# Transformer block on 8 cores: masked score product moved one round back, gate weight loads moved into later rounds, small work moved to other banks and engines

## What was changed

Six things are done together.
- The masked product of a tile (the second half of `outputs`, now `masked`) is issued one round later, between the q and the k projection; the rest of `outputs` is `crossed`. The back transposes follow the masked product.
- The two gate_a loads leave the place before round 0 and are issued by GpSimd in rounds 8 and 9.
- Small work goes from the score bank (4) to the state product's bank (7), the weight folds start a round earlier, and the coefficient transposes come last, in round 16.
- Three of the norm's small operations go from VectorE to GpSimd (`norm_small`), and the root is taken of var + EPS/f^2, so that the later product with f falls away.
- VectorE's reciprocal of the root is put between the first and the second operation of the rope.
- The coefficients' sums and products (`finalize` on VectorE in round 8) go to GpSimd in rounds 3, 5, 7 and 9 (`coefs`).

```diff
 (gpsimd)
-            q.wait_ge(sem["pe_g"], NT)
-            for g in range(2):
-                load(gate_a[g], slab(win_d, 2560 + g * 1024), f"ga{g}")
             def state(T):
                 q.wait_ge(sem["act_kv"], T + 1)
-                q.wait_ge(sem["pe_o"], T)
-                if T:
-                    q.wait_ge(sem["dve_gn"], 3 * T)
+                if T >= 2:
+                    q.wait_ge(sem["pe_o"], T)
...
+            def norm_small(T):
+                q.wait_ge(sem["dve_bn"], 2 * T + 2)
+                eng.tensor_tensor(out=gva[:], in0=gmv[:, :, 1], in1=ct[:, CT_E + 4 * T:CT_E + 4 * T + 4],
+                                  op=ALU.add).then_inc(sem["pool_gn"], 1)
+                eng.tensor_scalar(out=nmu[:], in0=gmv[:, :, 0], scalar1=-1.0, scalar2=1.0, op0=ALU.mult,
+                                  op1=ALU.mult).then_inc(sem["pool_gn"], 1)
+                if T >= 2:
+                    q.wait_ge(sem["act_on"], T - 1)
+                q.wait_ge(sem["act_gsq"], T + 1)
+                q.wait_ge(sem["pool_gn"], 3 * T + 2)
+                q.wait_ge(sem["dve_gn"], T + 1)
+                eng.tensor_tensor(out=gnb[:, T % 2, :], in0=nmu[:], in1=grs[:, T % 2, :], op=ALU.mult).then_inc(sem["pool_gn"], 1)
...
             for t in range(NT):
+                if t >= 2:
+                    norm_small(t - 2)
                 q.wait_ge(sem["dve_rope"], t + 1)
...
                 eng.tensor_tensor(out=rot[t % 2][:], in0=t1[t % 2][:], in1=t2[t % 2][:], op=ALU.add).then_inc(sem["pool_rope"], 1)
                 if t:
                     state(t - 1)
+                coefs(t)
                 if t < 6:
                     q.wait_ge(sem["pe_ada"], 5 + t)
                     ada_load(6 + t)
...
+                elif t in (8, 9):
+                    q.wait_ge(sem["pe_g"], NT)
+                    load(gate_a[t - 8], slab(win_d, 2560 + (t - 8) * 1024), f"ga{t - 8}")
+            norm_small(NT - 2)
 (tensor)
             for i in range(NT + 1):
-                if i >= 3:
-                    back_T(i - 3, 4)
                 if i < NT:
...
                     proj(q_s, i, 0)
+                if i >= 2:
+                    masked(i - 2)
+                if i >= 3:
+                    back_T(i - 3, 4)
+                if i < NT:
                     proj(k_s, i, 1).then_inc(sem["pe_qk"], 1)
...
-                if i:
-                    if i < NT:
-                        scores(i - 1)
-                        outputs(i - 1)
+                if i and i < NT:
+                    scores(i - 1)
+                    crossed(i - 1)
 (vector)
+            def root_r(T):
+                q.wait_ge(sem["act_gsq"], T + 1)
+                if T >= 2:
+                    q.wait_ge(sem["act_on"], T - 1)
+                eng.reciprocal(out=grs[:, T % 2, :], in_=gsq[:]).then_inc(sem["dve_gn"], 1)
             def rope(t):
...
                                   in1=cos_t[:, t, :].unsqueeze(1).broadcast_to([128, 16, 64]), op=ALU.mult)
+                if t >= 2:
+                    root_r(t - 2)
                 sb_ = sin_t[:, t, :].unsqueeze(1).broadcast_to([128, 8, 64])
...
             for i in range(NT + 1):
+                if i >= 2:
+                    norm_stats(i - 2)
                 if i >= 3:
                     out_evac(i - 3, 4)
-                if i == 8:
-                    finalize()
-                if i >= 2:
-                    norm_stats(i - 2)
-                    norm_scale(i - 2)
+                if i == NT:
+                    root_r(NT - 2)
```

More of the change, by code:

```diff
@@ L25 @@
 CF_N = 192
-CT_DV, CT_F, CT_F2 = 0, 64, 128
-CT_N = 192
+CT_DV, CT_E = 0, 64
+CT_N = 128
 CB_IDENT, CB_POOLA = 0, 128
@@ L48, in _consts @@
             ct[:, CT_DV + 4 * t + h] = gam[h] ** (-e)
-            ct[:, CT_F + 4 * t + h] = f
-            ct[:, CT_F2 + 4 * t + h] = f * f
+            ct[:, CT_E + 4 * t + h] = EPS / (f * f)
         j = il[:, None]; i = il[None, :]
@@ L92 @@
     "pe_qk dve_rope pool_rope pe_qkT act_qkT act_mod pe_v act_v pe_s dve_s pe_o pe_kv act_kv pool_S pool_R "
-    "dve_bn act_gsq dve_gn act_on pe_oT dve_ro dve_fin pe_fin act_crow pe_fold act_fold "
+    "dve_bn pool_gn dve_gn act_gsq act_on pe_oT dve_ro pool_fin pe_fin act_crow pe_fold act_fold "
     "pe_gate pe_br pe_y pe_h2 pe_f1 act_esc act_ysq act_yrt act_relu act_h2 act_fsq act_frt "
@@ L160, in build @@
         gva = take("gva", [128, 4], F32, 32)
+        nmu = take("nmu", [128, 4], F32, 32)
         gsq = take("gsq", [128, 4], F32, 32)
-        grc = take("grc", [128, 4], F32, 32)
         grs = take("grs", [128, 2, 4], F32, 32)
@@ new lines, in coefs @@
+            def coefs(t):
+                if t == 3:
+                    q.wait_ge(sem["act_mod"], 2)
+                    eng.tensor_tensor(out=cmc[:], in0=modcol(2), in1=cc[:, CC_ADAB + 16:CC_ADAB + 24], op=ALU.add).then_inc(sem["pool_fin"], 1)
+                    q.wait_ge(sem["pool_fin"], 1)
+                    eng.tensor_tensor(out=cmc[:], in0=cmc[:], in1=cc[:, CC_GQM:CC_GQM + 8], op=ALU.mult).then_inc(sem["pool_fin"], 1)
+                elif t == 5:
+                    q.wait_ge(sem["act_mod"], 4)
+                    eng.tensor_tensor(out=sf[:], in0=modcol(3), in1=cc[:, CC_ADAB + 24:CC_ADAB + 32], op=ALU.add).then_inc(sem["pool_fin"], 1)
+                elif t == 7:
+                    q.wait_ge(sem["act_mod"], 6)
+                    eng.tensor_scalar(out=af[:], in0=modcol(4), scalar1=1.0, scalar2=1.0, op0=ALU.add,
+                                      op1=ALU.mult).then_inc(sem["pool_fin"], 1)
+                    q.wait_ge(sem["pool_fin"], 4)
+                    eng.tensor_tensor(out=af[:], in0=af[:], in1=cc[:, CC_ADAB + 32:CC_ADAB + 40], op=ALU.add).then_inc(sem["pool_fin"], 1)
+                    q.wait_ge(sem["pool_fin"], 5)
+                    eng.tensor_tensor(out=af[:], in0=af[:], in1=cc[:, CC_GPF:CC_GPF + 8], op=ALU.mult).then_inc(sem["pool_fin"], 1)
+                elif t == 9:
+                    q.wait_ge(sem["act_mod"], 8)
+                    eng.tensor_tensor(out=cfc[:], in0=modcol(5), in1=cc[:, CC_ADAB + 40:CC_ADAB + 48], op=ALU.add).then_inc(sem["pool_fin"], 1)
+                    q.wait_ge(sem["pool_fin"], 7)
+                    eng.tensor_tensor(out=cfc[:], in0=cfc[:], in1=cc[:, CC_GQF:CC_GQF + 8], op=ALU.mult).then_inc(sem["pool_fin"], 1)
@@ L459, in pool_program @@
+            q.wait_ge(sem["tabs"], 32)
             for t in range(NT):
+                if t >= 2:
+                    norm_small(t - 2)
                 q.wait_ge(sem["dve_rope"], t + 1)
@@ L495, in pool_program @@
             w1_load(7)
+            norm_small(NT - 1)
             q.wait_ge(sem["pe_gate"], 16)
@@ L629, in scores @@
                 q.wait_ge(sem["act_qkT"], T + 1)
+                q.wait_ge(sem["dve_hT"], NT)
                 q.wait_ge(sem["dve_s"], T)
@@ L633, in scores @@
                     q.wait_ge(sem["dve_ro"], T - 1)
[L634 to L639, removed]
                 for hh in range(4):
@@ L643, in scores, with crossed @@
                 ins.then_inc(sem["pe_s"], 1)
-            def outputs(T):
+            def crossed(T):
                 b_o = 5 + T % 2
@@ L658, in outputs @@
                 if T < NT - 1:
-                    q.wait_ge(sem["act_kv"], T)
+                    if T < 7:
+                        q.wait_ge(sem["act_mod"], T + 2)
+                    else:
+                        q.wait_ge(sem["act_fold"], T - 6)
                     for hh in range(4):
@@ L664, in outputs, with masked @@
                     ins.then_inc(sem["pe_kv"], 1)
+            def masked(T):
+                b_o = 5 + T % 2
+                q.wait_ge(sem["act_v"], T + 1)
                 q.wait_ge(sem["dve_s"], T + 1)
@@ L677, in back_T @@
                 else:
-                    q.wait_ge(sem["act_kv"], NT - 1)
+                    q.wait_ge(sem["act_crow"], 1)
                     q.wait_ge(sem["dve_ro"], T)
@@ L682, in small_work @@
             def small_work(i):
-                q.wait_ge(sem["dve_s"], max(i - 1, 0))
-                if i >= 3:
-                    q.wait_ge(sem["dve_ro"], i - 2)
-                if i == 1:
+                if i == 0:
+                    q.wait_ge(sem["dve_mod"], 2)
+                elif i == 1:
                     q.wait_ge(sem["act_mod"], 1)
+                else:
+                    q.wait_ge(sem["act_kv"], i - 1)
                 if i < 8:
[L690 to L696, removed]
+                    ada_slab(4 + i, 7)
+                elif i < 16:
+                    n = i - 8
                     q.wait_ge(sem["wbp"], 16)
                     q.wait_ge(sem["dve_pw"], 1)
-                    eng.matmul(ps[:, 4, :], lhsT=poolw[:, n // 2, :], rhs=wbp_r[:, n, :], start=True, stop=True).then_inc(sem["pe_fold"], 1)
+                    eng.matmul(ps[:, 7, :], lhsT=poolw[:, n // 2, :], rhs=wbp_r[:, n, :], start=True, stop=True).then_inc(sem["pe_fold"], 1)
+                else:
+                    q.wait_ge(sem["pool_fin"], 8)
```

(26 more changed lines are left out.)

## The computation

```python
mod = silu(c) @ ada_w + ada_b                 # six vectors: shift, scale, gate of mixer and of MLP
h = rmsnorm(x, mix_pre_g) * (1 + sc_m) + sh_m
u, q, k, v, g, gate_logits = split(h @ w_in)  # 512 | 512 | 512 | 512 | 512 | 2048 columns
y_pool = pool_branch(u) @ w_branch_pool
# retention, 4 heads of 128, chunks of 64 (the kernel takes two chunks, 128 tokens, as a tile):
#   q, k rotated by rope; scores = (q k^T) * decay mask; o = scores v + q state
#   state = state * decay + k^T v
#   o_norm = (o - mean(o)) * rsqrt(var(o) + EPS) per head;  y_ret = (silu(g) * o_norm) @ w_branch_ret
merged = sigmoid(gate0) * y_pool + sigmoid(gate1) * y_ret
x = x + gt_m * rmsnorm(merged @ w_out, mix_post_g)
h = rmsnorm(x, ffn_pre_g) * (1 + sc_f) + sh_f
x = x + gt_f * rmsnorm(square(relu(h @ w_ff1)) @ w_ff2, ffn_post_g)
```

## The kernel as it stood

| | us |
|---|---|
| median of 3 runs | 950.87 (950.39 to 1076.37) |
| profiled execution, own time | 951.73 |
| its span, slowest core (core 1) | 950.2 |
| spans of the other cores | 938.6 to 950.1 |
| TensorE busy | 879.7 (93%) |
| VectorE busy | 423.6 (45%) |
| ScalarE busy | 374.6 (39%) |
| GpSimd busy | 124.8 (13%) |

### One profiled run, no edit

The page is one execution under the profiler, slowest core; times in us unless marked ns, Lnnn a source line. Parts: engine busy times, 40 slices in busy tenths (PEclk is TensorE's granted clock), DMA queues, the critical chain, the costliest instruction groups (busy, mean ns, idle before and its releaser), DMA issues.

```text
span 950.2 us, 13907 instructions; the slowest of 8 cores (938.6 to 950.2 us)
## 1 busy us (share of the span) xinstructions
PE 879.7 (93%) x4930; PEld 425.5 (45%) x4930; DVE 423.6 (45%) x847; ACT 374.6 (39%) x698; POOL 124.8 (13%) x106
## 2 busy tenths in 40 slices
PE   2489978889989999999999999999999999999996
PEld 1255435445544444444444444444444444444442
DVE  1267545677744445555544513443243333243122
ACT  3352344446662355774633313234132332233101
POOL 3241043646630000000010000000000000000000
PEclk9999998999999999999999999999999999999999
DMA  9999896760087328652199981300222001310021
GB/s 174 224 231 157 113 131 101 125 134 1 2 145 122 67 67 174 181 133 90 67 153 198 209 216 67 110 2 1 89 100 78 1 24 67 110 45 1 1 89 68
DMA packets 53029, 96.63 MB, mean 102 GB/s; under 512 B 2768, under 2 KB 34912, under 8 KB 52960
## 3 DMA queue, kind: packets, MB, share of 16 engines
q0 software_dynamic: 37520, 42.99, 31.0%
q1 hardware_dynamic: 15440, 52.74, 16.2%
HBM read 121.93 MB, written 16.79 MB: 146 GB/s over the span
## 4 chain that ended last, share of the span: by engine, by line
PE 76%; DMA 9%; DVE 8%; issue 3%; ACT 2%; POOL 1%; SPq 0%; DVEq 0%; ACTq 0%; POOLq 0%
PE ps L813 23%; PE ps L849 20%; PE ps L745 10%; PE ps L767 5%; PE ps L756 5%; PE ps L613 3%; DMA adaA<-ada_w 3%; PE ps L833 3%; DMA ada_s<-ada_w 3%; PE ps L558 2%; DMA xf<-x 2%; PE ps L591 2%; PE ps L547 2%; DVE t L1192 1%; DMA stE<-x1d 1%
## 5 line engine op out<-in xcount | busy, mean ns | idle before, releaser
L849 PE MATMUL ps<-w,hidden 128*128 128x512 bf16 x896 | 195.2, 379 | 0.9 <-DVE tmp L1267 0.9
L813 PE MATMUL ps<-h2T,w 128*128 128x512 bf16 x768 | 166.2, 379 | 0.0
L1325 DVE TENSOR_TENSOR hidden<-relu 128x512 bf16<-128x512 f32 x128 | 87.8, 691 | 108.2 <-ACT relu L1044 108.2
L849 PEld LDWEIGHTS ps<-w,hidden 128*128 128x128 bf16 x896 | 87.3, 98 | 104.9 <-issue 1.1
L1044 ACT ACTIVATE relu<-ps 128x512 f32<-128x512 f32 x128 | 76.5, 598 | 137.5 <-PE ps L813 126.4
L813 PEld LDWEIGHTS ps<-h2T,w 128*128 128x128 bf16 x768 | 75.1, 98 | 90.6
L973 ACT ACTIVATE junk<-ps 128x1024 bf16<-128x1024 f32 x32 | 32.8, 1024 | 189.7 <-PE ps L849 120.7
L1262 DVE RECIPROCAL stat<-stat 128x1 f32<-128x1 f32 x32 | 5.2, 163 | 198.6 <-ACT stat L976 198.6
L1001 ACT ACTIVATE esc<-ps,cc 128x512 f32<-128x512 f32 x64 | 42.3, 687 | 51.5 <-PE ps L745 51.3
L745 PE MATMUL ps<-hT,gate_b 128*128 128x512 bf16 x256 | 60.5, 379 | 1.3 <-DVE esc L1293 1.3
L745 PE MATMUL ps<-hT,gate_a 128*128 128x512 bf16 x256 | 60.5, 379 | 0.4 <-DVE esc L1293 0.4
(11 more groups left out here) (164 smaller groups left out, 1067.3 us busy)
## 6 DMA issues: line engine op xcount, KB each, us to landing
w<-w_ff POOLq DMA_DIRECT2D x16, 1024.0 KB, 17.5
xs<-x1d SPq DMA_DIRECT2D x24, 512.0 KB, 4.0
xf<-x SPq DMA_DIRECT2D x16, 512.0 KB, 9.4
xs<-x SPq DMA_DIRECT2D x16, 512.0 KB, 4.4
x1d<-xs SPq DMA_DIRECT2D x16, 512.0 KB, 2.8
out<-xs SPq DMA_DIRECT2D x16, 512.0 KB, 2.9
ada_s<-ada_w POOLq DMA_DIRECT2D x4, 1024.0 KB, 22.3
adaA<-ada_w POOLq DMA_DIRECT2D x4, 1024.0 KB, 13.7
```

What stands on the lines that cost most here:

```text
L813: ins = eng.matmul(ps[:, 4 + f % 2, :], lhsT=w1[s_][:, k, fo:fo + 128], rhs=h_t[:, k, :], start=k == 0, stop=k == 7)
L849: ins = eng.matmul(ps[:, yb + half, :], lhsT=hidden[f // 8][:, f % 8, tl * 128:(tl + 1) * 128], rhs=w2[s_][:, f % 4, half * 512:(half + 1) ...
L1325: eng.tensor_tensor(out=hidden[f // 8][:, f % 8, :], in0=relu_sc[min(b, 1)][f % 2][:], in1=relu_sc[min(b, 1)][f % 2][:], op=ALU.mult).then ...
```

## Forecast, written ahead of the run

TensorE was taken to bound the kernel. About 12 us from the slab load wait, its slow clock and the coefficients, 1 us from the rounds and zero at the stage's end made 951 less 13, 938 us; range 927 to 947.

## On the chip

Run time stayed within half a per cent, down by 0.38%.

The changed kernel takes 949.25 us against 952.78 us before: ratio 0.9962, 95% interval [0.9949, 0.9975]. That is 3.6 us faster, where 13 were forecast (938 us, range 927 to 947).

The account below looks back on a forecast made before the run.

Parts of the forecast that it names:

- waiting for the mask: Retention rounds: TensorE's masked product no longer waits for VectorE's mask, 0.7 us a round, not counted as shortening the rounds.
- The ring: Late retention rounds: a loop over ScalarE and GpSimd takes 7.7 us against 7.8 now, gaining perhaps 0.1 us each.
- the long load: Retention: a modulation slab's load falls from 17.26 to about 10 us, removing nearly all of TensorE's 7.7 us wait.
- together about 12 us: Retention: summed gain from the shorter slab load wait, less slow clock behind it, and coefficients taken off VectorE.
- its slow clock: Eight matmuls behind the slab wait took 3.44 us at lowered clock, 1.75 later; some 2 us more would go.
- the coefficients: Round 8: taking the coefficients off VectorE shortens that round by an estimated 2 to 3 us.
- some tenths a round: Retention rounds in which GpSimd issues a slab load may lose some tenths of a us.
- The end of the stage at zero: End of the stage with the retention rounds: the change was put at no gain, 0 us.
- the ring had slack: Rival, retention rounds: all 10.6 us of masking waits go, time about 928 us; no chance of its own given.
- GpSimd's small operations take near 1 us each: Rival: the ring grows to 10 us, 13 rounds lose 2 us each, about 965 us; no own chance given.

## Looking back

### Why the prediction was wrong: right mechanisms, but the load's gain was counted in full and new waits at nothing

The main cause of the measured outcome: the change removes 10.1 us of waiting for the mask and a long load wait on the slowest core, and replaces nearly all of it. By moving the norm's sums to GpSimd it closes a ring, a loop of steps in which an engine's next turn waits for its last one by way of the others, here over GpSimd and ScalarE. The ring takes 7.95 us a late round, where TensorE needs about 7.15, and GpSimd's load issues and coefficient operations lengthen it in the earlier rounds. With those sums back on VectorE and all else as changed, the late rounds took 7.16 us and the kernel 941.4 us against 953.9 before, 12.0 us by the ratio (0.9874) instead of 3.6.

Where the time went is seen by cutting the retention at ScalarE's evacuation of the state product, once a round (us, mean of the eight cores):

| rounds | before | changed | gate_a loads put back | norm's sums put back |
|---|---|---|---|---|
| the one with the long load | 15.9 | 8.9 | 16.5 | 8.5 |
| the next five | 42.7 | 44.8 | 44.7 | 43.4 |
| the next three, two of them with a gate_a issue | 27.5 | 28.0 | 25.6 | 25.5 |
| the last five | 39.5 | 40.2 | 40.0 | 37.6 |
| all 14 | 125.6 | 121.9 | 126.8 | 115.0 |

- **The ring was forecast, 7.7 us a round and a gain of 0.1 us; it took 7.95 and lost 0.1 a round (40.2 us for the last five, 39.5 before).** The part from normalising to the second state sum was right (229.33 to 235.48, 6.15 us, against 6.2). The small steps were put at 1.5 us and are 1.8 (235.48 to the next normalising at 237.27), since ScalarE turns q and k (1.02 us) and evacuates a fold between the root and the normalising. With the turning ahead of the root the round fell to 7.46 us. In the changed kernel TensorE shows the ring as 6 to 12 us of waiting for the turned q and k.

- **The step that failed is the sum "together about 12 us" for the long load, its slow clock and the coefficients, with the new place of GpSimd's other work put at some tenths a round or at nothing.** The load did land sooner, after 11.7 us instead of 17.3, and after 17.3 again with the gate_a loads put back. But its round gained 7.0 us, not the 9.7 counted: TensorE still waits 3.0 us for the load, and the eight matmuls behind it took 2.84 us against 3.44 before and 1.73 for the next eight, so most of the 2 us of slow clock stayed. Then part of the gain was paid back. gate_a's issues, 0.98 and 0.97 us of GpSimd, now lie in the ring, as do the coefficients' operations: the round with one issue and two of these operations took 9.73 us. Without the issues the three rounds there took 25.6 us, 1.9 less than before, which is near the 2 to 3 us forecast for the coefficients; with them 28.0. So the loads put back cost only 5.0 us: 7.6 lost in the one round, 2.5 won back in the three. The five rounds ahead, in which GpSimd also issues loads, lost 2.1 us together. On the slowest core TensorE's waits for slabs and fold weights are 9.3 us before and 9.3 after: the first is shorter (3.0 instead of 7.7 us), and later ones come up, each behind some 10 us of loading that starts only when GpSimd reaches the issue.

- **"The end of the stage at zero" missed a wait, but no net loss is shown there.** The second half of gate_b is issued at 260.8 us, lands after 24.5 us, and the gate stage waits 3.3 us for it on the slowest core, 1.2 to 3.3 on four. Before, it landed in 18.3 us on the slowest core and nothing waited. The coefficients are now transposed in the last round, so their broadcasts and the first rows of x load beside gate_b; with these held back it landed in 17.3 us. Against it stands a wait at about 387 us, behind a read-back of x, which was up to 4.3 us before and is at most 1.9 now: from the first gate product to the end the eight cores took 686.5 us in the mean before and 684.7 after.

- **The slowest core was not asked for.** From the first gate product to the end four cores took about 682 us and the four others 686 to 688. The late core of a pair lost at gate_b, and when that wait was removed it lost at 387 us instead, behind the read-back of x (up to 3.5 us); the time stayed (ratio 0.9954 against 0.9962). So a shorter wait on such a core is worth little until the next one on its way is gone too.

- **The rivals.** That the ring had slack and the rounds lost all 10.6 us was refuted by the 7.95 us round. That GpSimd's small operations take near 1 us each was refuted too: they take 0.20 us. It is their place behind two state sums that costs, not their length.

What stays open: how much of the remaining load wait would go if the slabs were issued by another queue; it wasn't tried. Nor were the move of the coefficients and that of the masked product run by themselves, so the 1.9 us of the three rounds are not shown to be the coefficients' alone.

### What to carry to other kernels

When work moves to an idle engine, ask which results it then stands behind in that engine's order, follow them round the loop until the same operation comes again, and add every member, those of the engines passed on the way and DMA issues too: that ring, not the engine's busy share, sets the round. A load wait that one transfer causes is worth its length only if the next loads are not just in time themselves. And a gain counts on the slowest core alone: read its next waits before adding up.

### What the runs showed of the hardware

A VectorE sum of two SBUF operands of only 4 elements a partition waits for GpSimd. In the kernel before it started at 225.58 beside a GpSimd sum that ended at 226.15, and took until then; with the sums back on VectorE the same operation took 0.16 to 1.29 us:

```profile
224.89 1.26 POOL L455 TENSOR_TENSOR Sbf<-Rst,kvc 128x512 bf16<-128x512 f32 x1
...
225.58 0.59 DVE L1214 TENSOR_TENSOR gva<-gmv,ct 128x4 f32<-128x4 f32 x1
```

The Trainium skill, SBUF — State Buffer, "Who interferes with whom", says that a VectorE instruction with two SBUF inputs contends with a GpSimd instruction that reads SBUF, and that the order of issue decides which of the two blocks; the trace agrees, with 0.59 us here, behind a sum that GpSimd began first, for what took 0.16 us elsewhere. It is not free: with the sums on VectorE, rounds in which this operation took 1.25 us beside GpSimd's second state sum took 8.13 us, and rounds in which it took 0.16 us took 7.16. Even so VectorE was the better place, since the ring, with the issues in it, cost more (115.0 us for the 14 rounds against 121.9).

In each profiled execution one core of a pair was early and the other late, by 2 to 12 us at the end: the second gate_b half landed after 20.2 to 21.1 us on cores 1, 2, 5 and 7 of the changed kernel and after 24.0 to 24.5 us on 0, 3, 4 and 6, which issued it 3 to 6 us later in their own spans than their partners in theirs. The Trainium skill, HBM Reference, "Specifications (TRN2)", says that the two cores of a pair share one memory domain's bandwidth; the pairs in the traces fit that, but no run here had one core of a pair alone.
